# The order of VectorE's input modulation at the end of a period of an attention and pooling block

### What is the reference?

```python
h = modulate(rms_norm(x, norm_pre_g), shift[:, None, :], scale[:, None, :])   # xn * (1 + scale) + shift
xa, ga, q, k, v, gb, gm = split_columns(h @ w_in)
y_a = pool_mixer(xa, pool_w, pool_scale) * silu(ga)
y_b = attend_latent(q, k, v, k_ctx, v_ctx, sink, ...) * silu(gb)
g = sigmoid(gm)
merged = g[..., :D] * (y_a @ w_branch_a) + g[..., D:] * (y_b @ w_branch_b)
out = x + gate[:, None, :] * rms_norm(merged @ w_out, norm_post_g)
```

### Which lines change?

`mod_lat(p + 2, range(4, 8))` behind the first half of the attention gate is split: chunks 4 and 5 are issued ahead of `gb(p + 1, 0)`, chunks 6 and 7 stay behind it. The instructions are the same.

```diff
@@ -1051,10 +1051,12 @@
             if hasA:
                 ga(p)
                 do_ybT(p)
+            if nxt:
+                mod_lat(p + 2, range(4, 6))
             if hasP:
                 gb(p + 1, 0)
             if nxt:
-                mod_lat(p + 2, range(4, 8))
+                mod_lat(p + 2, range(6, 8))
             if hasG:
                 do_mgT(p - 1)
             if hasP:
```

### What does the profiler show before the change?

The page is one execution under the profiler, slowest core; times in us unless marked ns, Lnnn a source line. Parts: engine busy times, 40 slices in busy tenths (PEclk is TensorE's granted clock), DMA queues, the critical chain, the costliest instruction groups (busy, mean ns, idle before and its releaser), DMA issues.

```text
span 2267.5 us, 67487 instructions; the slowest of 8 cores (2264.2 to 2267.5 us)
## 1 busy us (share of the span) xinstructions
PE 2196.5 (97%) x24216; PEld 1333.8 (59%) x24216; DVE 1491.7 (66%) x4226; ACT 1148.2 (51%) x2341; POOL 759.8 (34%) x983
## 2 busy tenths in 40 slices
PE   3699999999999999999999999999999999999998
PEld 2565566566656556556656655655655655655664
DVE  0456676776676667667677667666766766766765
ACT  1345445545545544544554554555454455455453
POOL 0233333333233333333333323323333333332332
PEclk7799999999999999999999999999999999999999
DMA  9991332332332333233234333223333323323312
GB/s 250 229 180 48 78 80 74 71 90 72 73 81 72 73 81 76 71 78 83 73 70 99 71 73 81 72 74 80 76 72 78 81 68 76 88 70 68 80 46 66
DMA packets 234452, 194.03 MB, mean 86 GB/s; under 512 B 197504, under 2 KB 205840, under 8 KB 231568
## 3 DMA queue, kind: packets, MB, share of 16 engines
q1 hardware_dynamic: 231680, 168.68, 31.6%
q0 software_dynamic: 2448, 21.04, 4.9%
HBM read 125.25 MB, written 33.56 MB: 70 GB/s over the span
## 4 chain that ended last, share of the span: by engine, by line
PE 95%; DMA 3%; ACT 1%; DVE 1%; issue 0%; another core or an unknown queue 0%; POOL 0%; SPq 0%; DVEq 0%; POOLq 0%; ACTq 0%
PE pb L580 31%; PE pb L587 24%; PE pb L875 10%; PE pb L933 10%; PE pb L772 7%; PE pb L829 7%; PE pb L867 5%; DMA s_PT<-x 2%; DMA s_ropet<-rope 1%; PE pb L533 0%; PE pb L359 0%; ACT s_xsb L489 0%; POOL s_kTp L651 0%; DVE s_ybT L539 0%
## 5 line engine op out<-in xcount | busy, mean ns | idle before, releaser
L580 PE MATMUL pb<-s_W,s_hT 128*128 128x512 bf16 (+1 forms) x3584 | 772.3, 364 | 0.0
L801 ACT ACTIVATE s_PT<-pb 128x512 bf16<-128x512 f32 x1024 | 528.5, 605 | 122.6 <-PE pb L772 122.0
L587 PEld LDWEIGHTS pb<-s_hT,s_W 128*128 128x128 bf16 x9216 | 526.7, 98 | 89.4 <-issue 66.9
L587 PE MATMUL pb<-s_hT,s_W 128*128 128x128 bf16 x9216 | 572.6, 220 | 0.3 <-issue 0.2
L580 PEld LDWEIGHTS pb<-s_W,s_hT 128*128 128x128 bf16 x3584 | 338.4, 98 | 309.4 <-issue 2.1
L856 ACT ACTIVATE s_Tm<-pb 128x512 bf16<-128x512 f32 x256 | 153.0, 598 | 388.0 <-PE pb L580 374.9
L811 DVE TENSOR_TENSOR s_PT<-s_PT,s_maskb 128x512 bf16<-128x512 bf16 (+1 forms) x384 | 191.9, 513 | 90.9 <-ACT s_PT L796 45.7
L879 POOL TENSOR_TENSOR s_mg<-s_ub,s_scr 128x512 bf16<-128x512 f32 x128 | 162.0, 1266 | 244.6 <-DVE s_scr L860 244.4
L875 PE MATMUL pb<-s_wmf,s_ybT 128*128 128x512 bf16 x1024 | 242.6, 380 | 0.0
L838 DVE SCALAR_TENSOR_TENSOR s_yb<-pb,s_small,s_Gb 128x64 bf16<-128x64 f32 x1024 | 220.1, 277 | 28.2 <-DVE s_small L835 1.1
L933 PE MATMUL pb<-s_wmf,s_mgT 128*128 128x512 bf16 x1008 | 227.8, 379 | 0.0
(11 more groups left out here) (126 smaller groups left out, 2628.8 us busy)
## 6 DMA issues: line engine op xcount, KB each, us to landing
s_xr<-x SPq DMA_DIRECT2D x63, 512.0 KB, 5.0
y<-s_xr SPq DMA_DIRECT2D x63, 512.0 KB, 2.8
s_xt<-x SPq DMA_DIRECT2D x62, 512.0 KB, 4.3
s_W<-w_in POOLq DMA_DIRECT2D x10, 1024.0 KB, 32.9
s_ropet<-rope SPq DMA_DIRECT2D x64, 128.0 KB, 2.1
s_wmf<-w_mod SPq DMA_DIRECT2D x2, 2048.0 KB, 12.8
s_W<-w_mod SPq DMA_DIRECT2D x2, 2048.0 KB, 26.7
s_wmf<-w_mod POOLq DMA_DIRECT2D x2, 2048.0 KB, 20.5
```

Source lines behind the costliest of these rows:

```text
L580: E("pe", lambda e, k=k: e.matmul(out=pb[:, c0:c0 + n], lhsT=h[:, k, :], rhs=W[:, wblk, k, c0:c0 + n], start=(k == 0), stop=(k == 7)), rea ...
L587: E("pe", lambda e, c=c, k=k: e.matmul(out=pb[:, c * 128:(c + 1) * 128], lhsT=W[:, wblk, k, c * 128:(c + 1) * 128], rhs=h[:, k, :], start= ...
L801: E("act", lambda e, g=g: e.activation(out=PT[:, jb, g, :], in_=banks[g][0][:, :], func=AF.Exp, scale=0.125), reads=[banks[g][1]], writes= ...
```

### How fast was the old version?

| quantity | before |
|---|---|
| median of 3 runs | 2268.99 us (2268.78 to 2269.59) |
| the profiled execution: its time, its span | 2269.59 us, 2267.5 us |
| TensorE (PE) busy | 2196.5 us, 97% |
| VectorE (DVE) busy | 1491.7 us, 66% |
| ScalarE (ACT) busy | 1148.2 us, 51% |
| GpSimd (POOL) busy | 759.8 us, 34% |
| mean granted TensorE clock of the cores | 0.984 to 0.989 of full speed |
| share of TensorE in the chain that ended last | 95% |

### What was predicted before the run?

TensorE, busy for 97% of the span, was taken to bound the kernel. A wait of 0.10 to 0.13 us in each of 62 periods gave 6 to 8 us, taken as 7: 2262.0 us, range 2257.5 to 2268.0.

### Faster or slower?

Change in run time: -0.38%.

The kernel with the change takes 2260.76 us (median), the kernel before 2268.91 us, timed beside it. The ratio is 0.9962, with a 95% interval from 0.9952 to 0.9973, so it is faster by 0.38%, or 8.2 us. Executions in which the cores of one die ran several per cent longer at a lower granted clock, like one at 2587 us here, are left out of every time in this document.

A forecast was written before the change was run, and what follows sets the result against it.

The forecast's parts named there:

- The main cause: Next period's key projection: its eighth matmul waits for VectorE's chunk 7, ready at 1043.31 and wanted at 1043.33.
- a wait hides in TensorE's busy time: In the key projection, TensorE waits for VectorE too briefly to be listed, because matmuls overlap; excess 0.13 us.
- Its size in one period: Key projection's first 16 matmuls: 1.02 us where 0.89 was expected; estimated gain 0.10 to 0.13 us a period.
- a group of 32: Matmuls of the same shape taking 1.78 us, 0.056 us each, so the projection's 16 should take 0.89 us.
- The signal: Between chunk 7's end and the eighth matmul: the time a signal needs makes this a wait; no size given.
- an end before the first matmul: Chunks 6 and 7 end near 1042.85, before the key projection's first matmul at 1042.94, and the wait goes.
- The sum: Gain over 62 periods at 0.10 to 0.13 us each: 6 to 8 us, taken as 7 us.
- other waits might take some back: Short waits elsewhere may take back some of the 6 to 8 us, so 7 us was taken.
- the gate would keep its place: Attention gate on VectorE starts when it did; chunks 4 and 5, about 0.5 us, fit the 0.92 us idle.
- the way to a slower kernel: Chunks 4 and 5 at 0.5 us each delay the attention gate, holding TensorE 0.1 us a period: 2275 us; slower 0.04.
- The 0.5 us apiece of the first four: VectorE's first four chunks run at a slow 0.5 us each, the pace feared for chunks 4 and 5.

### Why was the prediction right?

**The main cause.** The gain is the end of one short wait, of TensorE for VectorE. The key projection of the next period reads the eight chunks of modulated input in order, and its eighth matmul was due before chunk 7 was written and signalled. It began 0.167 us behind the seventh, where its neighbours stand 0.056 us apart. In an ordinary period the projection's first 16 matmuls took 1.02 us to the next group; with chunks 4 and 5 ahead of the gate they take 0.90 us, and the period falls from 33.49 to 33.37 us. Added up over the trace of core 3 the waits came to 9.1 us before and to nothing after; the measured gain is 8.2 us. That it is a dependency and not contention was shown by issuing the projection 1.74 us later on TensorE with VectorE's order untouched: the kernel took 2260.52 us instead of 2269.45. With chunk 4 alone ahead of the gate, chunk 7 was still being written beside the projection for 0.15 us, and an ordinary period had no loss.

**That a wait hides in TensorE's busy time, 97% of the span.** The prediction read it from the distances between the starts of groups, since no list of waits shows it. This held. Wherever there was a wait, the next group began 0.64 or 0.65 us after the end of the last chunk: in an ordinary period, in the latest period of the kernel before, and with five chunks behind the gate.

**Its size in one period.** Forecast at 0.10 to 0.13 us and first worked out as 0.13 us from a group of 32, it is 0.11 to 0.12 us. Without the wait the group takes 0.90 us straight behind the scores and 0.89 behind the merge gate; the group of 32 had suggested 0.89.

**The signal.** By the prediction's own figures for one period chunk 7 was ready at 1043.31 and the eighth matmul due at 1043.33, so there was a wait only through "the time that a signal needs", for which it gave no number. The records give it: 0.15 us from the end of the chunk to the start of the matmul. The mechanism stood on this term, and it was right without having been measured. The term also says how early chunk 7 must be: about 0.25 us behind the projection's first matmul costs nothing (an estimate, 0.40 us to the eighth matmul less 0.15). At 0.246 us, with the tanh in its own buffer, the distance was 0.90 us. The prediction aimed for an end before the first matmul, which the change reached (0.07 us before it), but half of the change would have done in an ordinary period.

**The sum.** Forecast at 6 to 8 us, and 7 us taken because other waits might take some back. No wait came back in these groups, and the miss lies on the other side: ten late periods, in which the wait was 0.24 to 0.47 us, hold 2.1 us more than ten ordinary ones would. The prediction looked at two periods, both ordinary, and multiplied by 62. With the late ones about 7 becomes 9.1 us. The forecast of 2262.0 us was 1.2 us too high. That is less than the timings resolve (the interval of the ratio stands for a gain of 6.1 to 10.9 us), so it is the traces, and not the time, that show what was left out.

**That the gate would keep its place.** It did: with the change it begins 0.67 us before the next period's first scores, as before, and the two chunks in front of it take 0.53 us of a gap of 0.92. So the way to a slower kernel, chunks at 0.5 us each that make the gate late, did not come about: these two took 0.53 us. The 0.5 us apiece of the first four was an average that misled: three of them take 0.30 us as well and one, the second, takes 1.3 us beside a GpSimd instruction; ahead of the gate GpSimd is idle.

**What the prediction did not see.** The gate's place is not fixed by TensorE alone. Its tanh shared a buffer with the pooling gate's, and so waited for VectorE to finish that gate. With chunk 3 moved behind the attention gate, the pooling gate ended 0.21 us earlier and the tanh began 0.12 us earlier, and the kernel lost 5.5 us, where one chunk's 0.245 us in 62 periods would be 15. With the tanh written into the gate's own buffer, and VectorE's order as before, the kernel took 2261.39 us, almost the whole gain of the change. What comes ahead of the gate on VectorE was thus part of the same chain: chunks 0 to 3, pooling gate, tanh, attention gate, chunks 4 to 7, projection. The change shortens its last part; it does not lengthen its first, because chunks 4 and 5 stand behind the pooling gate.

**What stays open.** Why some periods are late. In the kernel before, seven of the ten late periods have VectorE late by 0.14 to 0.22 us already before chunk 0; in one the pooling gate is late by 0.12 us, in one the tanh follows the pooling gate 0.29 us later than elsewhere, and in one, the longest, the gate follows its tanh 0.35 us later. On cores 0, 3 and 5 they are the same periods, which points at the program and not at chance, but no view names what was waited for. The change does not remove this lateness, it hides it: nine of the ten periods are as late in the kernel after, yet chunk 7 ends at most 0.23 us behind the first matmul there, inside the 0.25 us that cost nothing. The one late gate moved to another period and cost 0.02 us. With the tanh in its own buffer the wait is gone in nine of the ten, because the tanh no longer follows VectorE.

### What carries over to other kernels?

Where the bounding engine runs short overlapping instructions, look for waits below one instruction's length by the distance between group starts, and compare it with a group of the same shape that has its data long before. A consumer that starts on the first of several pieces still waits for the last, so the time to compare is the last piece's end with the matmul that reads it, and half of a chunk's time may be enough: here 0.12 us of wait against the 0.22 us that one chunk moves. Look over more than two periods before multiplying, and look at shared scratch buffers before taking any instruction's place as given.

### What did the runs show of the hardware?

The wait showed in no list: the records of the projection's matmuls kept their 217 to 230 ns and overlapped it. From the end of the last chunk to the next group was 0.65 us in every period that waited for it, but for one of 0.72 us with five chunks behind the gate; 0.15 us of it passes between the recorded end of the VectorE instruction and the start of the matmul that waited for it, and nine distances of 0.056 us are the rest. The same instruction on VectorE, 128 partitions by 128 elements, takes 0.30 us in most places, but the second of the first four took 1.315 us: it began at 1038.47, and a GpSimd addition of 512 columns ran from 1038.46 to 1039.72, almost to the end of the chunk. The pattern holds throughout: core 3 of the kernel before has 62 chunks above 0.9 us, and each ended 0.05 to 0.09 us behind the end of a GpSimd instruction. Near the start of the run some chunks read their input from PSUM (`pb`) instead of SBUF. At 165 us the same addition ran from 165.40 to 166.66 beside four of these, and they took 0.33 us each. So in this kernel a chunk that goes from SBUF to SBUF and starts beside this addition is finished only with it, and one that reads PSUM is not held up. What in the chip does this was not tested, nor whether moving the addition would gain time.

The addition and its neighbours in the kernel before: on GpSimd's timeline, among VectorE's instructions of line 539 in two short windows (before the addition began and while it ran), and, last, the two lines of the period at 165 us:

```profile
1038.46 1.26 POOL L879 TENSOR_TENSOR s_mg<-s_ub,s_scr 128x512 bf16<-128x512 f32 x1 [3.29 <-DVE s_scr L860]
```

```profile
L539 DVE TENSOR_SCALAR s_hT<-s_hT,s_gs,s_sh x1: 309/309/309, 1038.2 to 1038.2; 128x128 bf16<-128x128 bf16 x1
...
L539 DVE TENSOR_SCALAR s_hT<-s_hT,s_gs,s_sh x2: 301/808/1315, 1038.5 to 1039.7; 128x128 bf16<-128x128 bf16 x2
```

```profile
165.18 1.09 DVE L539 TENSOR_SCALAR s_hT<-pb,s_gs,s_sh 128x128 bf16<-128x128 bf16 x4
165.40 1.26 POOL L879 TENSOR_TENSOR s_mg<-s_ub,s_scr 128x512 bf16<-128x512 f32 x1 [3.76 <-DVE s_scr L860]
```
